# A hybrid encoder layer on eight cores: no barrier between merge and feed-forward, the last two feed-forward channel sets summed together by chunk, x1 in five buffers, stores from the sums

## The diff under test

- The barrier between merge and feed-forward goes. The sums facc, which were a buffer of their own made after the merge's buffers were freed, now lie in 17 pieces in the merge's buffers (mTh, wo, the gates' outputs and the gates' weights). TensorE begins the up of group 0 after the last tile's product, with the last three tiles' transposes between the groups.
- The weights of set 1 are loaded as soon as the merge's last products are done; their place was free before the barrier, too.
- The sets 6 and 7 are done together by chunk: the ups are ordered (6,0), (7,0), (6,1), (7,1), ..., and one down sums both sets' eight products in a bank. VectorE adds once for both. hT has four buffers in place of two.
- The weights of set 7 are loaded when the downs of set 5 have ended, which is behind the up of (6,0).
- x1 comes back into five buffers (the merge's xt and x1s), the first five tiles at the start of the feed-forward. The last sum is written into facc, and y is stored from there. The third norm vector is loaded with the first two.

```diff
@@ -1101,22 +1102,33 @@
...
+        xt = [sb(es6, f"xt{i}", [128, D]) for i in range(2)]
...
-        wd0 = qflat[:, 4096:8192].rearrange("p (f n) -> p f n", f=4)
+        hflat = HG_all[:, :, :].rearrange("p a n -> p (a n)")
+        oflat = OT_all[:, :, :].rearrange("p a n -> p (a n)")
+        wu = [w[:, 0:4096].rearrange("p (k n) -> p k n", k=8) for w in (qflat, hflat)]
+        wd = [w[:, 4096:8192].rearrange("p (f n) -> p f n", f=4) for w in (qflat, hflat)]
+        hT = [oflat[:, i * 2048:(i + 1) * 2048].rearrange("p (f n) -> p f n", f=4) for i in range(4)]
+        mflat = mTh[:, :, :].rearrange("p a n -> p (a n)").bitcast(F32)
+        oflat32 = wo[:, :, :].rearrange("p a n -> p (a n)").bitcast(F32)
+        sflat = sgs[:, :, :].rearrange("p a n -> p (a n)")
+        gflat = wgs[:, :].bitcast(F32)
+        facc = ([mflat[:, i * D:(i + 1) * D] for i in range(8)] + [oflat32[:, i * D:(i + 1) * D] for i in range(4)]
+                + [sflat[:, i * D:(i + 1) * D] for i in range(2)] + [gflat[:, i * D:(i + 1) * D] for i in range(3)])
@@ -1144,8 +1156,9 @@
...
         v_y = signal("v_y")
-        d_y = [signal(f"d_y{i}") for i in range(2)]
-        d_xy = [signal(f"d_xy{i}") for i in range(2)]
+        d_y = signal("d_y")
+        x1b = xt + x1s
@@ -1220,26 +1233,27 @@
...
-            for tl in range(NOWN + LAG):
+            for tl in range(NOWN):
                 if tl == NOWN - 1:
...
-                    ins.then_inc(p_tr.h, p_tr.up(("f", tr)))
...
+        def pe_row_transposes(tr):
+            T.wait_ge(v_xb.h, v_xb.at(("f", tr)))
...
+            ins.then_inc(p_tr.h, p_tr.up(("f", tr)))
@@ -1303,46 +1317,31 @@
...
 
-        sync_merge()
-        pool_merge()
-        pe_merge()
-        act_merge()
-        dve_merge()
-        all_engines_wait_for_all()
...
-        facc = sb(es7, "facc", [128, NOWN, D])
...
-        groups = [(fg, ci) for fg in range(8) for ci in range(NC)]
+
+        groups = [(fg, ci) for fg in range(6) for ci in range(NC)] + [(6, 0)]
+        for ci in range(NC):
+            groups += [(7, ci)] + ([(6, ci + 1)] if ci + 1 < NC else [])
         NG = len(groups)
+        number = {fc: g for g, fc in enumerate(groups)}
+
+        downs = [[(fg, ci)] for fg in range(6) for ci in range(NC)] + [[(6, ci), (7, ci)] for ci in range(NC)]
+        down_of = {fc: d for d, dn in enumerate(downs) for fc in dn}
 
         def pool_ffn():
-            load_ffn(1, wu[1], wd[1])
             for g, (fg, ci) in enumerate(groups):
                 c0, n = chunks[ci]
-                if ci == 1 and 1 <= fg < 7:
+                if g == 0:
+                    G.wait_ge(p_yz.h, p_yz.at(("z", 7, NC - 1)))
+                    load_ffn(1, wu[1], wd[1])
+                if ci == 1 and 1 <= fg < 6 or (fg, ci) == (6, 0):
                     G.wait_ge(p_dn.h, p_dn.at(("end", fg - 1)))
                     load_ffn(fg + 1, wu[(fg + 1) % 2], wd[(fg + 1) % 2])
                 for f4 in range(4):
                     u = 4 * g + f4
                     G.wait_ge(a_relu.h, a_relu.at(u))
-                    if f4 == 0 and g >= 2:
-                        G.wait_ge(p_dn.h, p_dn.at(("group", g - 2)))
-                    G.tensor_tensor(out=hT[g % 2][:, f4, 0:n], in0=rl[u % 2][:, 0:n], in1=rl[u % 2][:, 0:n],
+                    if f4 == 0 and g >= 4:
+                        G.wait_ge(p_dn.h, p_dn.at(("group", down_of[groups[g - 4]])))
+                    G.tensor_tensor(out=hT[g % 4][:, f4, 0:n], in0=rl[u % 2][:, 0:n], in1=rl[u % 2][:, 0:n],
                                     op=ALU.mult).then_inc(g_h.h, g_h.up(u))
 
@@ -1350,6 +1349,8 @@
             c0, n = chunks[ci]
             if ci == 0:
                 T.wait_ge(d_wf[fg % 2].h, d_wf[fg % 2].at(("d", fg)))
+            if fg == 0:
+                T.wait_ge(v_xnf.h, v_xnf.at(("f", (c0 + n) // 128 - 1)))
             for f4 in range(4):
...
-        def pe_down(g):
-            fg, ci = groups[g]
+        def pe_down(d):
+            fg, ci = downs[d][0]
             c0, n = chunks[ci]
-            T.wait_ge(g_h.h, g_h.at(4 * g + 3))
+            last = [4 * number[fc] + 3 for fc in downs[d]]
+            T.wait_ge(g_h.h, g_h.at(last[0]))
...
                     ps = take(("d", *key), a_acc if fg == 0 else v_acc, key)
-                    for f4 in range(4):
-                        ins = T.matmul(ps[:, :], lhsT=hT[g % 2][:, f4, tq_ * 128:(tq_ + 1) * 128],
-                                       rhs=wd[fg % 2][:, f4, half * 512:(half + 1) * 512], start=f4 == 0, stop=f4 == 3)
+                    for x, (f, _) in enumerate(downs[d]):
+                        if x == 1 and tq_ == 0 and half == 0:
+                            T.wait_ge(g_h.h, g_h.at(last[1]))
+                        h = hT[number[f, ci] % 4]
+                        for f4 in range(4):
+                            ins = T.matmul(ps[:, :], lhsT=h[:, f4, tq_ * 128:(tq_ + 1) * 128],
...
                     ins.then_inc(p_dn.h, p_dn.up(key))
-            p_dn.found[p_dn.name, ("group", g)] = p_dn.n
+            p_dn.found[p_dn.name, ("group", d)] = p_dn.n
             if ci == NC - 1:
                 p_dn.found[p_dn.name, ("end", fg)] = p_dn.n
...
+        def downs_after(g):
...
+            if g > number[6, 0]:
+                return [down_of[groups[g]]] if g < NG and groups[g][0] == 7 else []
+            return [down_of[groups[g - 1]]] if g >= 1 else []
+
         def pe_ffn():
-            for g in range(NG + 1):
-                if g < NG:
-                    pe_up(g)
-                if g >= 1:
-                    pe_down(g - 1)
+
+            taken.clear()
+            taken.extend([[(v_mix, NOWN - 2)], [(v_mix, NOWN - 2)], [(v_mix, NOWN - 1)], [(v_mix, NOWN - 1)]])
+            T.wait_ge(v_mix.h, v_mix.at(NOWN - 3))
+            for g in range(NG):
+                pe_up(g)
+                if g < LAG:
+                    pe_row_transposes(NOWN - LAG + g)
+                for d in downs_after(g):
+                    pe_down(d)
 
         def act_ffn():
-            for g in range(NG + 1):
-                if g < NG:
...
-                                    a_acc.h, a_acc.up(key))
...
+                    if u >= 2:
+                        A.wait_ge(g_h.h, g_h.at(u - 2))
+                    A.activation(out=rl[u % 2][:, 0:n], in_=bank[place["u", u]][:, 0:n], func=AF.Relu).then_inc(
+                        a_relu.h, a_relu.up(u))
...
+        def act_rows(ci):
+            c0, n = chunks[ci]
+            for tl in range(c0 // 128, (c0 + n) // 128):
+                A.wait_ge(v_acc.h, v_acc.at((6, tl, 1)))
+                act_row_rstd(tl)
...
         def dve_ffn():
-            for g, (fg, ci) in enumerate(groups):
+            for d, dn in enumerate(downs):
...
-                    tl = c0 // 128 + tq_
+                for tl in range(c0 // 128, (c0 + n) // 128):
                     if fg > 0:
...
                             V.tensor_tensor(out=dst, in0=dst, in1=bank[place["d", *key]], op=ALU.add).then_inc(
                                 v_acc.h, v_acc.up(key))
-                    if fg == 7 and tl >= 1:
+                    if fg == 6 and tl > c0 // 128:
                         dve_rows(tl - 1)
-            dve_rows(NOWN - 1)
+                if fg == 6:
+                    dve_rows((c0 + n) // 128 - 1)
+
+        NX1 = len(x1b)
 
         def dve_rows(tl):
             V.wait_ge(a_rstd.h, a_rstd.at(("y", tl)))
-            if tl == 0:
-                V.wait_ge(d_gpf.h, d_gpf.at(0))
-            V.scalar_tensor_tensor(out=facc[:, tl, :], in0=facc[:, tl, :], scalar=stat[tl % 4][:, 2:3], in1=gpf[:],
+            V.scalar_tensor_tensor(out=facc[tl], in0=facc[tl], scalar=stat[tl % 4][:, 2:3], in1=gts[:, GPOSTF, :],
                                    op0=ALU.mult, op1=ALU.mult).then_inc(v_fn.h, v_fn.up(tl))
             V.wait_ge(v_fn.h, v_fn.at(tl))
-            V.wait_ge(d_xy[tl % 2].h, d_xy[tl % 2].at(tl))
-            V.tensor_tensor(out=xt[tl % 2][:], in0=xt[tl % 2][:], in1=facc[:, tl, :], op=ALU.add).then_inc(v_y.h, v_y.up(tl))
+            V.wait_ge(d_xy[tl % NX1].h, d_xy[tl % NX1].at(tl))
+            V.tensor_tensor(out=facc[tl], in0=facc[tl], in1=x1b[tl % NX1][:], op=ALU.add).then_inc(v_y.h, v_y.up(tl))
+
+        def load_x1(tl):
+            Y.wait_ge(d_x1[tl % 3].h, d_x1[tl % 3].at(tl))
+            Y.dma_start(out=x1b[tl % NX1][:], in_=X1_d[tl, :, :]).then_inc(d_xy[tl % NX1].h, d_xy[tl % NX1].up(tl, 16))
 
         def sync_ffn():
-            Y.dma_start(out=gpf[:], in_=gv[2, :, :]).then_inc(d_gpf.h, d_gpf.up(0, 16))
+            Y.wait_ge(v_xb.h, v_xb.at(("f", NOWN - 1)))
+            for tl in range(NX1):
+                load_x1(tl)
             for tl in range(NOWN):
-                if tl >= 2:
-                    Y.wait_ge(d_y[tl % 2].h, d_y[tl % 2].at(tl - 2))
-                Y.dma_start(out=xt[tl % 2][:], in_=X1_d[tl, :, :]).then_inc(d_xy[tl % 2].h, d_xy[tl % 2].up(tl, 16))
-                if tl >= 1:
-                    store_y(tl - 1)
```

(118 more changed lines are left out.)

51 lines of the change are left out of this document (8 added, 43 removed).

## The program it belongs to

```python
m   = sigmoid(g_a) * y_a + sigmoid(g_b) * y_b
mix = m @ w_o
x   = x + rms_norm(mix, g_post_mix)                       # x1
hf  = jnp.square(jax.nn.relu(rms_norm(x, g_pre_ffn) @ w_up))   # D_FF = 4096
x   = x + rms_norm(hf @ w_down, g_post_ffn)               # y
```

## Where the time went without the edit

| what | value |
|---|---|
| median of 3 runs | 2636.35 us (2635.93 to 2638.07) |
| profiled execution, its own time | 2640.03 us |
| its span on the slowest core | 2638.7 us (cores: 2629.3 to 2638.7) |
| PE busy | 2023.1 us, 77% |
| DVE busy | 1865.7 us, 71% |
| ACT busy | 1755.5 us, 67% |
| POOL busy | 365.3 us, 14% |

### Profiler output for the unedited kernel

One profiled execution on the slowest core, in us unless ns is written; L12 is line 12 of the kernel. 1 busy time (PEld: TensorE's weight loads), 2 busy tenths in 40 slices (PEclk: granted clock), 3 DMA queues, 4 the chain that ended last, 5 costly groups with the idle time before them and its releaser, 6 DMA issues.

```text
span 2638.7 us, 41489 instructions; the slowest of 8 cores (2629.3 to 2638.7 us)
## 1 busy us (share of the span) xinstructions
PE 2023.1 (77%) x11117; PEld 847.6 (32%) x11298; DVE 1865.7 (71%) x3134; ACT 1755.5 (67%) x2445; POOL 365.3 (14%) x398
## 2 busy tenths in 40 slices
PE   2899888887475766667766766667998599999993
PEld 1444444443121222212221221213444244444441
DVE  1599999998685888898889889895445703434355
ACT  1588888886686999999999999995224442111132
POOL 4122222222100000000000000000110033333321
PEclk8899999998687999999999999998999899999996
DMA  8343333323119111111111111101843432332226
GB/s 158 110 120 120 97 100 112 113 88 53 41 48 184 45 41 41 37 41 37 41 41 36 37 41 37 41 25 33 100 37 100 159 54 36 47 47 33 33 73 183
DMA packets 133761, 185.99 MB, mean 70 GB/s; under 512 B 56608, under 2 KB 91424, under 8 KB 131488
## 3 DMA queue, kind: packets, MB, share of 16 engines
q1 hardware_dynamic: 85936, 148.46, 19.5%
q0 software_dynamic: 47600, 34.87, 10.5%
HBM read 169.91 MB, written 48.26 MB: 83 GB/s over the span
## 4 chain that ended last, share of the span: by engine, by line
PE 33%; ACT 21%; DVE 20%; issue 16%; DMA 6%; SPq 1%; POOL 1%; DVEq 1%; ACTq 1%; POOLq 0%
ACT sb_e L994 11%; PE big L1357 8%; PE big L1370 8%; DVE sb_uc L563 5%; PE big L1208 4%; ACT sb_lb L1002 3%; DMA y_own<-sb_xty 3%; ACT sb_ab L1010 2%; PE big L923 2%; DVE sb_rr L657 2%; DVE sb_t L1025 2%; DMA sb_W<-w_in 2%; PE big L355 1%; PE pe L355 1%; DVE sb_uc L559 1%
## 5 line engine op out<-in xcount | busy, mean ns | idle before, releaser
L994 ACT ACTIVATE sb_e<-big 128x1024 bf16<-128x1024 f32 (+3 forms) x650 | 617.2, 1100 | 79.0 <-PE big L928 70.9
L1436 DVE TENSOR_TENSOR sb_facc<-sb_facc,big 128x512 f32<-128x512 f32 x238 | 161.9, 687 | 291.5 <-PE big L1370 291.3
L1002 ACT ACTIVATE sb_lb<-sb_pp 128x1024 bf16<-128x1024 bf16 (+3 forms) x325 | 367.8, 1132 | 0.3 <-DVE sb_pp L1030 0.3
L1010 ACT ACTIVATE sb_ab<-big 128x1024 bf16<-128x1024 f32 (+3 forms) x325 | 355.3, 1093 | 15.1 <-PE big L939 6.5
L923 PE MATMUL big<-sb_QT_all,sb_kv 64*128 64x512 bf16 (+3 forms) x1280 | 248.8, 381 | 132.0 <-ACT sb_e L994 81.4
L1394 ACT ACTIVATE sb_rl<-big 128x512 f32<-128x512 f32 (+1 forms) x160 | 84.8, 533 | 331.3 <-PE big L1357 321.0
L978 PE MATMUL po<-sb_w,sb_kv 128*64 128x512 bf16 (+3 forms) x1280 | 188.9, 373 | 80.1 <-DVE sb_OT_all L1054 40.0
L939 PE MATMUL big<-sb_lb,sb_ntri 128*128 128x512 bf16 (+3 forms) x621 | 179.1, 369 | 90.7 <-ACT sb_lb L1002 87.6
L1025 DVE TENSOR_TENSOR sb_t<-sb_fb,sb_e 128x1024 bf16<-128x1024 bf16 (+3 forms) x325 | 199.4, 614 | 35.6 <-DVE sb_e L1021 2.3
L1030 DVE TENSOR_TENSOR sb_pp<-sb_t,sb_e 128x1024 bf16<-128x1024 bf16 (+3 forms) x325 | 199.3, 613 | 34.1 <-DVE sb_t L1025 0.5
L951 PE MATMUL big<-sb_lb,sb_nutri 128*128 128x512 bf16 (+3 forms) x585 | 166.5, 365 | 73.1 <-ACT sb_ab L1010 71.4
(11 more groups left out here) (176 smaller groups left out, 3260.1 us busy)
## 6 DMA issues: line engine op xcount, KB each, us to landing
sb_kv<-KV_d SPq DMA_DIRECT2D x160, 256.0 KB, 2.6
sb_xT<-xT SPq DMA_DIRECT2D x16, 2048.0 KB, 11.7
KV_d<-sb_kvc SPq DMA_DIRECT2D x32, 512.0 KB, 4.0
X_d<-sb_x1s SPq DMA_DIRECT2D x17, 512.0 KB, 3.8
sb_xty<-X_d SPq DMA_DIRECT2D x17, 512.0 KB, 4.3
sb_xt<-xown SPq DMA_DIRECT2D x16, 512.0 KB, 4.8
y_own<-sb_xty SPq DMA_DIRECT2D x16, 512.0 KB, 5.1
sb_W<-w_in POOLq DMA_DIRECT2D x40, 128.0 KB, 29.0
```

The lines of the kernel that those rows point to most:

```text
L994: A.activation(out=dst[:, :, lo:512], in_=ZZ[:, g, :, lo:512], func=AF.Exp).then_inc(a_e.h, a_e.up((n, g)))
L1002: A.activation(out=lb[n % 2][:, :, lo:512], in_=pp[n % 2][:, :, lo:512], func=AF.Ln, bias=1.0).then_inc(a_l.h, a_l.up(n))
L1010: A.activation(out=ab[n % 2][:, :, lo:512], in_=XX[:, :, lo:512], func=AF.Exp).then_inc(a_x.h, a_x.up(n))
```

## A guess before measuring

The feed-forward was taken as bound by TensorE except at its two ends; 10 + 30 - 23 - 3 = 14 us less gave 2623 us, between 2611 and 2634 us.

## On the chip

Faster: a run takes 1.0% less time than it did.

The changed kernel took 2610.86 us (median of four executions), the kernel before 2637.1 us: ratio 0.9898, 95% interval 0.9878 to 0.9917, or 27 us less. The profiled execution took 2610.45 us and spans 2609.1 us on its slowest core, core 5.

A forecast was written before the change was run, and what follows sets the result against it.

The forecast's parts named there:

- The front: Start of the feed-forward: without the barrier the first down begins near 2116 us, not 2126.6; about 10 us less.
- The back: End of the kernel: stores spread over five chunks, x1 loaded ahead, end near 2608 us; about 30 us less.
- The load of set 7: Next up waits for set 7's weights: TensorE stalls for the landing, then restarts at a low clock; plus 23 us.
- Contention: Set 1's weights share the queues with the merge's row loads; plus 3 us.
- The strongest way to the other side: Joint last stage below TensorE's rate, load competing with x1: back gives only 10 us, 2643 us; chance of slower 0.07.

## Afterwards

### Why the prediction was wrong in size and right in direction

The prediction said 14 us less: 10 us from the front, 30 us from the back, 23 us lost to the load of set 7's weights, 3 us to contention. Measured, by the stretches, were 27.6 us less on the mean of the cores, and 27 us by the whole times.

**The main cause of the gain.** It has two parts. At the end of the kernel the rows of y came out at the pace of one store per 5.5 us, since SyncE waited for a store of y before each load of x1 and held two buffers; VectorE stood 31.2 us behind it. And between the last sum of x1 and the first down product lay 24.7 us of barrier, restart and two groups' ups. The change cut the first (from the first down to the end it is 509.9 us before, and 477 us with the changed kernel when it has no load of set 7's weights to wait for: 32.5 us) and made the second 8.8 us (15.9 us). Against them stand 18 us for the stall at set 7's weights and 2.7 us for row tiles beside the load of set 1's weights. Nearly the whole gain can be had without most of the change: the kernel before, with nothing but five x1 buffers and stores from the sums, took 0.9904 of its time, beside 0.9898 for the changed kernel, with intervals that overlap.

**The front: predicted -10, measured -15.9. This step failed in size, by the most.** The prediction took the merge's last norm at 2104 us and let relu and square bring the first down near 2116 us, with no row for these 12 us. They took 5.6: the first relu began 0.1 us behind ScalarE's last norm, the squares followed at about 1 us, and the down began at 2112.5 us behind a norm that ended at 2106.9. In the kernel before, on core 0, relus there begin 1.73 us apart, since each waits for TensorE's up:

```profile
2120.03 0.60 ACT L1394 ACTIVATE sb_rl<-big 128x512 f32<-128x512 f32 x1 [1.13 <-PE big L1357]
2121.76 0.60 ACT L1394 ACTIVATE sb_rl<-big 128x512 f32<-128x512 f32 x1 [1.13 <-PE big L1357]
```

In the changed kernel the first ups were done already, and relu and square ran at their own pace. With the barrier put back into the changed kernel, and the load of set 1's weights behind it, the stretch took 25.2 us again, and the kernel was only some 10 us faster than before.

**The back: predicted -30, measured -32.5. Right.** The reason was right as well: loads and stores chained through two buffers. In the kernel before with nothing but five x1 buffers and stores from the sums, this stretch was 25.0 us shorter. The prediction, though, credited the joint sets and the buffers together. Each alone removes the chain's cost: the joint sets with the old two buffers took 495.0 us in this stretch, with five buffers 495.5.

**The load of set 7: predicted +23, measured +18.2. This step failed in size.** The stall and its reason, that the next up needs a buffer which the last down of set 5 has only just left, were right. Its length was taken from the median of four landings on core 0 before, 19.6 us; in the changed kernel the load landed in 13.4 us on core 5 and TensorE stood 15.1 us. The low clock behind the gap cost 2.9 us on core 5, as forecast (32 matmuls in 9.97 us for 7.07), and 1.4 to 2.9 us over the cores. With the load left out (and set 7 computed with set 5's weights, so that the output is another) six cores were 18 us shorter in this stretch, 477.0 to 477.7 us.

The 19.6 us do not come from company. In the kernel before, the pair of loads for set 7 had its core's queues to itself as well; on core 0 (2470 to 2500 us, with 2.13 MB in all, of which the loads are 2.10) and on core 2 (2463 to 2493 us) the second load landed after

```profile
sb_HG_all<-w_dn POOLq DMA_DIRECT2D x1, 1024.0 KB, 20.2
```

```profile
sb_HG_all<-w_dn POOLq DMA_DIRECT2D x1, 1024.0 KB, 14.1
```

Over the eight cores it was 13.1 to 20.2 us before and 12.5 to 15.1 us after. The prediction read its rows from core 0, on which every one of these loads was slow (17.9 to 20.2 us). What makes the same load slow on some cores, no run here shows.

**Contention: predicted +3, measured +2.7** (92.4 to 95.1 us for the row tiles, 98.1 on the worst core). It fell on x1's first sums, one of which waited for its load of x, 5.4 us on core 5:

```profile
DVE sb_x1s L1306 <- DMA sb_xt<-xown: 5.4, 1, 5.4
```

On every core this wait (0.3 to 5.9 us) is within 0.2 us what its row tiles took beyond 92.4 us.

**The strongest way to the other side**, that the joint sets would not run at TensorE's rate and the time would be 2643 us, did not come. The joint downs do wait for their own up's last square, but 1.2 us in each chunk of 512 rows, of which this is the first on core 5:

```profile
2485.97 1.02 PE L1376 MATMUL big<-sb_HG_all,sb_OT_all 128*128 128x512 bf16 x4 [1.21 <-POOL sb_OT_all L1344]
```

So the misses of 6, 5 and 2.5 us all lay on one side and add up to the 13 us between the forecast gain and the measured one.

**What the change could have been.** The same barrier-free kernel with the sets apart took 489.6 us from the first down to the end (489.3 to 489.9 over the cores), against 495.5 with the sets joined: the joint order pays 18 us of stall to spread work that five buffers already let flow. By whole times the two can't be separated (0.9907 with an interval of 0.9875 to 0.9939, and 0.9898 with 0.9878 to 0.9917).

**What stays open.** With the sets apart and no barrier this stretch is 489.6 us; in the kernel before with five buffers it is 484.9. Both reach set 7's first down 412 us behind the first one, so some 4 us of the 4.7 lie in the last set. The waits of VectorE on core 0 place them. With the sets apart and no barrier, 2530 to 2607 us:

```profile
DVE sb_mTh L1456 <- PE big L1374: 7.6, 4, 7.1
DVE sb_wgs L1467 <- ACT sb_stat L1440: 2.1, 1, 2.1
DVE sb_mTh L1467 <- ACT sb_stat L1440: 1.3, 2, 1.0
DVE sb_wo L1467 <- ACT sb_stat L1440: 1.0, 1, 1.0
DVE sb_sgs L1467 <- ACT sb_stat L1440: 0.9, 1, 0.9
```

In the kernel before with five buffers, 2530 to 2610 us:

```profile
DVE sb_facc L1436 <- PE big L1370: 7.6, 4, 7.1
DVE sb_facc L1446 <- ACT sb_stat L1420: 0.4, 1, 0.4
```

The wait for TensorE is the same. The wait for ScalarE's norm of a row is 5.3 us in the one and 0.4 us in the other: the barrier-free kernel finishes the last row of each chunk at the chunk's end, right behind that row's adds, while the kernel before puts the next chunk's first adds between. That this order is the cause is read from the rows; the barrier-free kernel with the old order was not tried. Nor was it tried whether stores from the sums do the work without the three further buffers.

### What to carry to other kernels

Before two cures are paid for, ask whether they cure the same chain: here spreading the last rows over chunks and giving x1 more buffers each removed it, and the first cost an 18 us stall that the second did not. When a queue waits for its own store before it issues the next load, its pace is a landing time per row; more buffers together with a store from another tile lift it without moving a byte less. And before a duration read from one core goes into a sum, look at the other cores, and ask what paced it there: the same load landed after 13.1 to 20.2 us over the cores of one execution, and relus that came 1.7 us apart behind TensorE came 1.0 us apart without it.

### What the runs showed of the hardware

- A 512 KB store landed in 5.1 us when SyncE issued it right behind a load in the two-buffer chain, and in 2.9 us (2.6 us for the very last) when loads ran five tiles ahead and each went out behind the store. The Trainium skill ("DMA: Bandwidth & Descriptors", Anatomy of one DMA — SWDGE (gpsimd) path) puts most of a transfer's fixed 2 us down to waiting until its last byte is confirmed in the target memory. It says so of transfers that GpSimd issues; these stores are SyncE's, and no run here separates that part.
- A pair of weight loads, 1024 KB each in SBUF, landed 9.1 and 13.4 us after issue when nothing else moved on its core, and 13.1 and 21.7 us beside the row tiles of the merge (changed kernel, core 5). With nothing else moving on its core the pair of set 7 took 15.4 and 20.2 us on core 0 of the kernel before, and 8.7 and 14.1 us on core 2 in the same execution. Bytes and queue of the core do not tell the landing time alone.
- TensorE's granted clock fell below 1.00 in long busy stretches too: on cores 6 and 7 of the kernel without set 7's load it was 0.85 and then 0.81 in the two windows of 40 us from 2480 to 2560 us, with TensorE busy for 38.0 to 38.9 us of each, while cores 4 and 5 of the same die kept 1.00. Cores 6 and 7 took 15 to 16 us longer from the first down to the end. What sets it there, no run shows.
